# A decoder layer on one core: attention probabilities divided by their sums before they are transposed, in place of dividing the outputs

## The edit

The probabilities of four heads are multiplied by the reciprocals of their sums in `s_sb`, by VectorE, as soon as the four are exponentiated, and are transposed after that, one slab later than before. The reciprocals are no longer spread over the columns, transposed and copied out; the outputs in the banks `oa` and `ob` are split straight into `o_hi` (ScalarE, `high_tiles`) and `o_lo` (VectorE, `rest_tiles`), without the tile `oT`. The copies of the transposed heads move from slabs 6 to 9 to slabs 7 to 10, and the products with the values from slab 10 to slab 11.

```diff
     "attn": (KVH, [("qa", 0), ("qb", 1)] + [(f"s{h}", h % 4) for h in range(QPK)]
-             + [(f"p{h}", h % 4) for h in range(QPK)] + [("ra", 0), ("rb", 1), ("oa", 2), ("ob", 3)]),
+             + [(f"p{h}", h % 4) for h in range(QPK)] + [("oa", 2), ("ob", 3)]),
...
# TensorE
             def turn_probs(j, heads):
+                pe.wait_ge(shares, j * 2 + heads[0] // 4 + 1)
                 for h in heads:
-                    pe.wait_ge(prob, j * QPK + h + 1)
                     bank = free_bank("attn", j, f"p{h}")
...
-                if 5 <= at <= 8:
-                    turn_probs(j, (2 * (at - 5), 2 * (at - 5) + 1))
-                if at == 10:
-                    pe.wait_ge(spread, j + 1)
-                    turn_rows("attn", j, ("ra", "rb"), share_c)
+                if 6 <= at <= 9:
+                    turn_probs(j, (2 * (at - 6), 2 * (at - 6) + 1))
+                if at == 11:
                     weighted(j)
...
-            pe.wait_ge(o_split, KVH - 1)
+            for what in ("oa", "ob"):
+                wait_bank("attn", KVH - 2, what)
...
                     if j == 0 and l == 12:
-                        pe.wait_ge(o_split, KVH)
+                        for what in ("oa", "ob"):
+                            wait_bank("attn", KVH - 1, what)
...
# ScalarE
-                if at == 10:
-                    act.wait_ge(shares, j + 1)
-                    den = soft[:, 48:64].rearrange("p (h b) -> p b h", b=TOK)
-                    act.activation(share_c[:, :, :].rearrange("p t (h d) -> p t h d", d=HD),
-                                   den.unsqueeze(3).to_broadcast([P, TOK, QPK, HD]), ACT.Copy).then_inc(spread, 1)
-                if at == 11:
-                    for b, what in enumerate(("ra", "rb")):
-                        bank = bank_ready("attn", j, what)
-                        act.activation(share_r[:, 2 * b:2 * b + 2, :], two_tiles(bank), ACT.Copy
-                                       ).then_inc(bank_out[bank], 1)
-                if at == 14:
-                    read_bank("attn", j, "oa")
-                    read_bank("attn", j, "ob")
-                    act.activation(o_hi[:, bass.ds(j * TPG, TPG), :], oT[:, :, :], ACT.Copy).then_inc(tile_hi, 1)
+                if at == 13:
+                    high_tiles("attn", j, ("oa", "ob"), o_hi, j * TPG)
...
# VectorE
+            def normalised(j, half):
+
+                h0 = 4 * half
+                dve.wait_ge(prob, j * QPK + h0 + 4)
+                den = soft[:, 48 + 2 * h0:56 + 2 * h0]
+                ch.link(dve.tensor_tensor(den, den, soft[:, 32 + 2 * h0:40 + 2 * h0], ALU.add))
+                ch.link(dve.reciprocal(den, den))
+                share = den.rearrange("p (h b) -> p h b", b=2)
+                for b, (c0, c1) in enumerate(((0, P), (P, 3 * P))):
+                    part = s_sb[:, h0:h0 + 4, c0:c1]
+                    last = dve.tensor_tensor(part, part, share[:, :, b].unsqueeze(2).to_broadcast([P, 4, c1 - c0]),
+                                             ALU.mult)
+                last.then_inc(shares, 1)
...
                 if at in (4, 6):
                     maxima(j, (at - 4) // 2)
-                if 6 <= at <= 9:
-                    for h in (2 * (at - 6), 2 * (at - 6) + 1):
+                if at in (6, 8):
+                    normalised(j, (at - 6) // 2)
+                if 7 <= at <= 10:
+                    for h in (2 * (at - 7), 2 * (at - 7) + 1):
                         bank = bank_ready("attn", j, f"p{h}")
                         dve.tensor_copy(pT[:, h, :], spare[:, bank, 0:3 * P]).then_inc(bank_out[bank], 1)
-                if at == 10:
-
-                    dve.wait_ge(prob, j * QPK + QPK)
-                    den = soft[:, 48:64]
-                    ch.link(dve.tensor_tensor(den, den, soft[:, 32:48], ALU.add))
-                    dve.reciprocal(den, den).then_inc(shares, 1)
-                if at == 12:
-                    for b, what in enumerate(("oa", "ob")):
-                        read_done("attn", j, ("ra", "rb")[b])
-                        bank = bank_ready("attn", j, what)
-                        two = slice(2 * b, 2 * b + 2)
-                        dve.tensor_tensor(oT[:, two, :], two_tiles(bank), share_r[:, two, :], ALU.mult
-                                          ).then_inc(bank_out[bank], 1)
-                if at == 15:
-                    dve.wait_ge(tile_hi, high_no("attn", j, "o") + 1)
-                    at = bass.ds(j * TPG, TPG)
-                    dve.tensor_tensor(o_lo[:, at, :], oT[:, :, :], o_hi[:, at, :].bitcast(F32), ALU.subtract
-                                      ).then_inc(o_split, 1)
+                if at == 14:
+                    rest_tiles("attn", j, ("oa", "ob"), o_hi, o_lo, j * TPG)
```

More of the change, by code:

```diff
@@ L122 @@
 }
-SPLIT_USES = {"xT": LN_USES, "ln1": LN_USES, "attn": [("o", 3)],
+SPLIT_USES = {"xT": LN_USES, "ln1": LN_USES, "attn": [("oa", 2), ("ob", 3)],
               "ssd": [("ya", 2), ("yb", 3)], "merge": SPARE["merge"][1], "ln2": LN_USES}
@@ L128 @@
 SEVEN_LINKS = 6
-ATTN_LINKS = 7
+ATTN_LINKS = 10
 SSD_LINKS = 2 * (1 + 3 * 2 * (CONV - 2))
@@ L333, in build_decoder_layer @@
         v_j = placed("v_j", [P, TOK, HD], F32, 47 * K)
-        oT = placed("oT", [P, TPG, SEQ], F32, 48 * K)
-        share_c = placed("share_c", [P, TOK, W], F32, 52 * K)
-        share_r = placed("share_r", [P, TPG, SEQ], F32, 6 * K)
         k_rot = placed("k_rot", [P, TOK, KVH, 2, HD], F32, 52 * K)
@@ L465, in build_decoder_layer @@
         shares = sem("shares")
-        spread = sem("spread")
-        o_split = sem("o_split")
         taps = sem("taps")
```

## What the kernel has to compute

```python
def sliding_window_attention(q, k, v, sinks):
    ...                                     # blocks of 128 queries, each against 256 keys
    s = jnp.einsum('bnqhgd,bnkhd->bnhgqk', qb, kk) * (dh ** -0.5)
    s = jnp.where(mask[None, :, None, None], s, -jnp.inf)
    m = jnp.maximum(jnp.max(s, axis=-1, keepdims=True), sink)
    p = jnp.exp(s - m)
    denom = jnp.sum(p, axis=-1, keepdims=True) + jnp.exp(sink - m)
    o = jnp.einsum('bnhgqk,bnkhd->bnqhgd', p / denom, vv)
    return o.reshape(bsz, t_len, hq * dh).astype(q.dtype)
...
    y_a = sliding_window_attention(q, k, v, attn_sinks) @ w_attn_o
```

## The kernel as it stood

| what | before |
|---|---|
| time, median of three runs | 2660.31 us |
| span of the profiled execution | 2657.8 us |
| TensorE matmuls (PE) | 2633.9 us, 99% of the span |
| VectorE (DVE) | 1997.8 us, 75% |
| ScalarE (ACT) | 1371.5 us, 52% |
| chain that ended last | PE 95%, DVE 3%, ACT 1% |
| 800 to 875 us, one group of attention: PE, DVE, ACT busy | 74.81, 50.91, 37.62 us |

### Its profile

One profiled execution on the slowest core, in us unless ns is written; L12 is line 12 of the kernel. 1 busy time (PEld: TensorE's weight loads), 2 busy tenths in 40 slices (PEclk: granted clock), 3 DMA queues, 4 the chain that ended last, 5 costly groups with the idle time before them and its releaser, 6 DMA issues.

```text
span 2657.8 us, 36761 instructions
## 1 busy us (share of the span) xinstructions
PE 2633.9 (99%) x12570; PEld 2187.7 (82%) x12570; DVE 1997.8 (75%) x2402; ACT 1371.5 (52%) x1710; POOL 129.6 (5%) x170
## 2 busy tenths in 40 slices
PE   9999999999999999999999999999999999999997
PEld 7888888888887788888888888888888888888886
DVE  6999997688666665677777765444789999977986
ACT  4555555455444554566555554444365555554553
POOL 1000000000000000211111100000000000000000
PEclk9999999999999999999999999999999999999999
DMA  7666666666655546665655565667666666666664
GB/s 224 199 197 202 193 198 213 211 201 196 204 173 148 153 150 198 206 181 180 179 177 174 180 180 166 190 190 248 203 209 198 194 206 192 202 204 230 209 208 171
DMA packets 286467, 513.96 MB, mean 193 GB/s; under 512 B 19664, under 2 KB 53120, under 8 KB 284320
## 3 DMA queue, kind: packets, MB, share of 16 engines
q1 hardware_dynamic: 279824, 485.03, 58.5%
q0 software_dynamic: 4880, 25.36, 2.6%
q10 hardware_dynamic: 1664, 2.26, 0.2%
HBM read 506.23 MB, written 6.36 MB: 193 GB/s over the span
## 4 chain that ended last, share of the span: by engine, by line
PE 95%; DVE 3%; ACT 1%; issue 0%; DMA 0%; ACTq 0%; POOLq 0%; POOL 0%; SPq 0%; DVEq 0%
PE acc L798 13%; PE acc L800 13%; PE acc L799 13%; PE acc L902 5%; PE acc L904 5%; PE acc L903 5%; PE acc L884 5%; PE acc L886 5%; PE acc L885 5%; PE spare L902 4%; PE spare L904 4%; PE spare L903 4%; PE spare L885 3%; PE spare L884 3%; PE spare L886 3%; PE spare L767 2%
## 5 line engine op out<-in xcount | busy, mean ns | idle before, releaser
L1795 DVE TENSOR_TENSOR w_lo<-land,w_hi 128x1024 fp32r<-128x1024 f32 (+1 forms) x956 | 1151.1, 1222 | 495.8 <-ACT w_hi L1346 488.0
L1346 ACT ACTIVATE w_hi<-land 128x1024 fp32r<-128x1024 f32 (+1 forms) x956 | 976.4, 1029 | 909.4 <-PE acc L800 324.1
L798 PE MATMUL acc<-w_hi,a_hi 128*128 128x512 f32 (+1 forms) x1168 | 443.9, 380 | 1.1 <-DVE w_lo L1795 1.1
L800 PE MATMUL acc<-w_hi,a_lo 128*128 128x512 f32 (+1 forms) x1168 | 428.8, 367 | 0.0
L799 PE MATMUL acc<-w_lo,a_hi 128*128 128x512 f32 (+1 forms) x1168 | 427.5, 366 | 0.0
L798 PEld LDWEIGHTS acc<-w_hi,a_hi 128*128 128x128 f32 x1168 | 220.3, 189 | 44.9 <-issue 10.1
L800 PEld LDWEIGHTS acc<-w_hi,a_lo 128*128 128x128 f32 x1168 | 220.2, 189 | 37.5
L799 PEld LDWEIGHTS acc<-w_lo,a_hi 128*128 128x128 f32 x1168 | 220.6, 189 | 36.5 <-issue 3.6
L884 PE MATMUL acc<-w_hi,a_hi 128*128 128x512 f32 x560 | 220.0, 393 | 0.7 <-DVE w_lo L1795 0.7
L886 PE MATMUL acc<-w_hi,a_lo 128*128 128x512 f32 x560 | 218.3, 390 | 0.0
L885 PE MATMUL acc<-w_lo,a_hi 128*128 128x512 f32 x560 | 217.8, 389 | 0.0
(11 more groups left out here) (393 smaller groups left out, 4302.7 us busy)
## 6 DMA issues: line engine op xcount, KB each, us to landing
land<-w_in SPq DMA_DIRECT2D x232, 512.0 KB, 3.8
land<-ffn_w_gate SPq DMA_DIRECT2D x176, 512.0 KB, 3.9
land<-ffn_w_up SPq DMA_DIRECT2D x176, 512.0 KB, 4.2
land<-ffn_w_down SPq DMA_DIRECT2D x176, 512.0 KB, 4.8
land<-w_ssd_o SPq DMA_DIRECT2D x64, 512.0 KB, 4.2
land<-w_in SPq DMA_DIRECT2D x132, 128.0 KB, 2.3
land<-w_attn_o SPq DMA_DIRECT2D x32, 512.0 KB, 4.2
land<-w_out SPq DMA_DIRECT2D x32, 512.0 KB, 4.5
```

The lines of the kernel that those rows point to most:

```text
L798: pe.matmul(to, rows_hi, hi, start=first, stop=False)
L800: mm = pe.matmul(to, rows_lo, hi, start=False, stop=last)
L1346: act.activation(w_hi[:, l % SPLIT, 0:deep, 0:width], land[:, l % LAND, 0:deep, 0:width], ACT.Copy).then_inc(high, 1)
L1795: dve.tensor_tensor(w_lo[:, l % SPLIT, 0:deep, 0:width], land[:, l % LAND, 0:deep, 0:width], w_hi[:, l % SPLIT, 0:deep, 0:width].bitcast(F ...
```

## Measured

Slower: a run takes 0.69% more time than it did.

The changed kernel takes 2678.93 us (median of 5 runs, 2677.43 to 2679.82) against 2660.28 us (5 runs, 2659.59 to 2660.46): 18.65 us more, a ratio of 1.0069 with a 95% interval of 1.0058 to 1.0080. It is slower, as forecast, but by half as much again as the forecast 12 us, and just above its range of 2666 to 2678 us. The profiled execution took 2677.43 us, with a span of 2675.8 us.

The account below looks back on a forecast made before the run. TensorE was taken to bound the attention stretch, every wait lost in full. Three loop groups at 1.4 + 3.0 - 1.0 = 3.4 us and 1.8 in the last made 12 us slower: 2672 us, between 2666 and 2678.

Parts of the forecast that it names:

- The wait at slab 10: Attention loop: VectorE's copies, rotation and split take 5.8 us where TensorE needs slab 10 after 2.8; TensorE loses 3.0 us.
- The wait at slab 6: Attention loop: slab 6's split follows the first normalisation, until 822.5, where TensorE could begin at 821.1; it loses 1.4 us.
- The gain: Attention: TensorE no longer does eight transposes of the spread reciprocals, about 1.0 us gained in each of four groups.
- The last group: Last attention group, without rotation: two closely packed normalisations estimated at 1.4 us each, less 1.0, cost 1.8 us.
- The sum: Whole kernel: three loop groups at 3.4 us each, 10.2 in all, and 1.8 in the last; together 12 us slower.
- The strongest way to the other side: VectorE reaches slabs 6 and 10 earlier, stalls vanish, four gains of 1.0 us stay: 2656 us; chance of faster 0.08.

## Looking back

### Why the forecast had the mechanism right and the size too small

The main cause of the loss is the new place of the copies of heads 6 and 7, right ahead of the rotation of the next group's queries, while TensorE's products with the values have gone from slab 10 to slab 11. VectorE then does its split of slab 10 too late, TensorE stands idle for 3.05 us, and afterwards runs the larger part of slab 10 at half its clock, which costs about 1.55 us more: 4.6 us in each of three groups. With nothing but that split put ahead of the rotation the kernel took 2664.16 us, where the changed kernel takes 2678.93 and the kernel before 2660.28 to 2660.39. And the kernel before, with nothing but these steps put one slab later and no new division, took 2677.46 us. No run separates the later copies from the products that left slab 10. The products took 2.75 us before the change (835.08 to 837.83), so by an estimate from that trace they would have covered most of the wait had they stayed.

Point by point:

- *The wait at slab 10 costs 3.0 us in each of three groups.* Right: the wait measures 3.05 us in the first group (from 835.56 to 838.61), and the trace names a wait of 2.9 us in each of the three. It was worked out as copies, rotation and split (5.8 us) against one slab of TensorE's own work (2.8 us), and the order of VectorE's steps was as forecast.
- *The wait at slab 6 costs 1.4 us.* Right in size: 1.54 in all. The forecast placed it at the split behind the normalisation; most of it, 1.05 us, stands already ahead of the transposes, which wait for the multiplied probabilities, and 0.49 behind them.
- *The gain is 1.0 us a group.* Right in size: the eight transposes took 0.97 us, from 834.11 to 835.08 in the trace of before. With the split of slab 10 put ahead of the rotation, so that its wait is gone, a group took 56.63 us, 0.72 more than before, near 1.54 less 0.97.
- *The last group costs 1.8 us, two normalisations at 1.4 us each less 1.0.* Measured 1.75, though its two delays are not alike: about 0.9 us ahead of the transposes of the first half, and about 1.6 ahead of a slab behind the second (1001.49 to 1002.37 and 1007.18 to 1008.76 in the trace of the changed kernel, counted like the 3.05). The sum of the two was right, their shares were not.
- *The sum is 12 us.* This is the step that failed: each group of the loop was summed as 1.4 + 3.0 - 1.0 = 3.4 us, and it measured 5.4 to 5.5. The forecast said that every wait of TensorE is lost in full, and put nothing for what a wait does to the work behind it: it took slab 10 itself at its usual 2.8 us. It took 4.39 us: the granted clock, 1.00 (the 2.4 GHz level) in every attention stretch before the change, was 0.50 (1.2 GHz) from 839 to 841 us, after the engine had been idle, and the matmuls started 0.43 us apart in place of 0.23. With 26 transposes put into the wait, so that the slab was just as late but the engine not idle, the clock stayed at 1.00, the slab took 2.88 us and the kernel 2673.44 us; its groups were 1.46 to 1.64 us shorter than in the changed kernel. About 4.7 us of the 6.65 by which the forecast fell short are this, three times 1.56. The rest is in small pieces: some 0.2 us a group by which the two waits and the gain were sized short, some 0.3 us a group that was not taken apart, and 0.4 us by which the medians differ more than the attention in the two traces (18.65 against 18.2).
- *The strongest way to the other side: VectorE reaches slabs 6 and 10 early enough, and only the gain stays, 2656 us.* It did not: its copies at slab 10, at 832.68 us, wait for transposes that TensorE does only ahead of slab 9, at 832.16, so VectorE could not come earlier however much time it had.

The Trainium skill (TensorE: Matmul & The Clock Gate, the part on the HAM clock gate) says that this clock has two levels, that the lower one is the default, and that it is activity that lifts it. The traces here agree as far as they go: 1.00 through unbroken work and through the wait filled with transposes, 0.50 behind the idle waits of the changed kernel. The same page says, in the part on HAM oscillation, that a wait repeated in every round of a loop can pay for the lower clock each time; here it was paid in three groups out of three, though without the multiplications, behind waits as long, in only one of three.

That the division costs VectorE more work is the smaller part. With the multiplications left out, so that the outputs are not divided, the kernel still took 2670.91 us, and the waits of 2.9 us at slab 10 were still there. Of the 8.0 us that came back a part is likely the clock's, which in the execution that was traced fell in only one of the three groups.

### What to carry to other kernels

Ask of each step that a change moves which engine needs what stands behind it in the same program: VectorE was busy for only 40 of the 61 us of a group of the changed kernel and still held TensorE up, because the one result TensorE needed next stood behind 4.7 us of copies and rotation that nobody needed yet. When a step moves later, see also what work the waiting engine loses that had hidden the delay. And price an idle gap of TensorE at more than its length: look for the granted clock behind it, for here a gap of 3.05 us cost 4.6 where the clock fell.

### What the runs showed of the hardware that was not expected

- The granted clock fell to 0.50 behind a wait that the trace gives as 2.88 to 2.89 us, in three groups of three, and returned to 1.00 while slab 10 was still running. In the kernel without the multiplications a wait of 2.90 us left the clock at 1.00 in two groups and not in the third. So after gaps that the trace gives as nearly equal the clock fell in some cases and not in others, and each fall costs about 1.5 us; what decides between them is not shown. The times of that kernel spread over 7.4 us (2667.18 to 2674.62), those of the kernel before over 1.6. Its fastest execution has a mean granted clock of 0.998, its four slowest have 0.995 or 0.996.
- The fall does not come at one place. In the changed kernel the first matmul behind the wait is already slow (0.79 us at 838.61, where 0.50 is usual); without the multiplications, in the third group, six matmuls of slab 10 start 0.23 to 0.33 us apart from 955.33 on before the pace drops to 0.43 at 956.82. A look at the first matmul behind a gap is not enough.
- Twenty-six transposes of the identity, 0.12 us each, kept the granted clock at 1.00 through the same delay, and the slab behind them took 2.88 us, where the slab ahead of the delay takes 2.83 in the changed kernel.
- A burst of transfers at 353 GB/s, with all DMA engines nearly always busy (share 0.99), did not slow the matmuls beside it in the run with the filled wait: the products with the values start in pairs 0.65 us apart there, as they do before the change beside 68 GB/s.
